# Modulation sums folded by eight transfers and GpSimd adds before one transpose

## The chip, the cores and the metric

The kernel runs on one core of one Trainium2 chip. Five engines work beside each other: TensorE (PE, matmuls; its weight loads are shown as PEld), VectorE (DVE), ScalarE (ACT), GpSimd (POOL) and SyncE (SP), which here issues nearly all DMA transfers. Each works through its own instructions in order and waits on semaphores for the others. The metric is device time in microseconds, the median of several runs.

## The reference

A transformer block with two layers on 256 tokens and 256 context tokens of width 1024. Each layer is a feed-forward network, a mixer and a second feed-forward network, each followed by a norm. The part that matters here is the modulation: for the token stream (from `c`) and for the context (from `c_ctx`), nine vectors of 1024 are computed per layer and shift, scale or gate the stages.

```python
for l in range(DEPTH):
    mods = jnp.split((jax.nn.silu(c) @ w_ada[l] + b_ada[l])[:, None, :], N_MOD, axis=-1)
    mods_c = jnp.split(jax.nn.silu(c_ctx) @ w_ada[l] + b_ada[l], N_MOD, axis=-1)
    h = post_norm(h, 0.5 * mods[2] * swiglu(modulate(h, mods[0], mods[1]), ffn1_up[l], ffn1_down[l]),
                  ln_g[l, 0], ln_b[l, 0])
    ...
def swiglu(u, w_up, w_down):
    a, v = jnp.split(u @ w_up, 2, axis=-1)
    return (jax.nn.silu(a) * v) @ w_down
```

So the modulation is a product of two vectors of 1024 with a weight matrix of 1024 by 9216 per layer, all in fp32.

## The kernel before

All large products are done in chunks. A chunk is 128 output columns: SP loads its fp32 weights into `raw`, ACT makes `w_hi` (L1331), DVE makes the rest `w_lo` (L1936), and PE multiplies hi by hi, hi by lo and lo by hi (L909 to L911), for each of eight slices of 128 inputs, 24 matmuls of 512 columns. `raw` has two slots and `w_hi` and `w_lo` have four, so that DVE makes the weights of chunk r + 4 when PE has ended chunk r, and SP loads chunk r + 6 when DVE is done with that of chunk r + 4.

The up projection of a feed-forward network (`up`) has 11 bodies of four chunks (q = 0 to 3): q = 0 and 2 are the halves that go through the silu on ACT, q = 1 and 3 the ones that DVE multiplies in (L2230), after which ACT and DVE split the product into `g_hi` and `g_lo` (L2236). The middle bodies are a loop (`Fori`). The down projection (`down`) has four bodies of eight parts (five or six slices each). In the first layer's `down` the last body is cut into context and token halves, because the norm's statistics of the first half run beside the second half.

The modulation is spread over these stages. Its 36 blocks of 512 columns are blocks 0 to 3 at the start and blocks 4 to 35 beside three `up` stages (nine each: blocks 4, 16 and 25 on) and two `down` stages (three and two). For a block SP loads four pairs of weight slices (`ada_load`, L718), and DVE multiplies and adds them, with one factor per partition, into two sums of 128 by 512 (`ada_products`: L2311 and L2314), one for each stream. These sums still lie over 128 partitions. PE turns them by eight transposes of 128 by 128 into PSUM banks 4 and 5 (`ada_columns`, L896), ACT adds up each turned square along its row by eight copies with a running sum (`ada_totals`, L1513), and DVE adds the bias and writes `mods` (`ada_add`, L1975).

In a body of `up` DVE's products of block b are placed q by q: pair 0 after the weights of q = 0, pair 1 after those of q = 1, pairs 2 and 3 around q = 2 and q = 3. PE's eight transposes for the block before stand after chunk q = 0 of that body, ACT's totals after q = 2 and DVE's addition at the end. DVE's first product of a block overwrites the sums and so waits for the transposes (`ada_turned`). In `down` the transposes and totals stand after part q = 6 of the block's own body.

One sum used `scr[4]`, the other `ada_acc1`. GpSimd has little to do: two memsets and part of the norm sums (`late_sums`) in each layer, multiplications in the last `up` stage, and two additions at the end. The order on every engine is written out by hand in the code.

## Time and profile before

| | us |
|---|---|
| median of 3 runs | 2426.55 (2426.24 to 2426.64) |
| the profiled execution, its own time | 2427.91 |
| span of the profiled execution | 2426.1 |
| PE busy | 2387.3 (98%) |
| DVE busy | 1552.4 (64%) |
| ACT busy | 1077.0 (44%) |
| POOL busy | 61.7 (3%) |

The granted TensorE clock is 0.997 of full speed over the span. Matmuls overlap, so a matmul's busy time is longer than the step from one to the next: for what a matmul costs on a busy PE, read the starts. The profile's part 4 follows the chain of work that ended last; 89% of the span lies on PE there. Idle time of an engine that is not on that chain costs nothing.

### The profile page before, as it was taken

How to read it: one execution, taken by the hardware profiler on the slowest of the kernel's cores; microseconds unless marked ns; L12 is line 12 of the kernel's file. 1: busy time of each engine (PE TensorE's matmuls, PEld its weight loads, DVE VectorE, ACT ScalarE, POOL GpSimd, SP SyncE). 2: the span in 40 equal slices, each digit the busy share in tenths (PEclk: the TensorE clock that was granted, in tenths of full speed). 3: DMA queues.
4: the chain of work that ended last, by engine and by line, in shares of the span. 5: the costliest groups of instructions: out<-in, count | busy, mean ns of one | idle time of the engine just before them, and what ended most of it. 6: DMA issues, size and time to landing. Idle time of an engine off the chain costs nothing.

```text
span 2426.1 us, 36405 instructions
## 1 busy us (share of the span) xinstructions
PE 2387.3 (98%) x13274; PEld 2058.3 (85%) x13274; DVE 1552.4 (64%) x2584; ACT 1077.0 (44%) x2178; POOL 61.7 (3%) x72
## 2 busy tenths in 40 slices
PE   7999999999999999999999999999999999999998
PEld 4888889887888778898888898888898888999998
DVE  6777567445546555568775367876566556667875
ACT  6443324434435434364343254343245346555544
POOL 0000000000000000020000000000000000001220
PEclk9999999999999999999999999999999999999999
DMA  8566354332222322326663326664434433556654
GB/s 277 177 188 190 88 181 122 87 87 70 68 63 79 96 79 62 112 79 201 187 186 99 96 83 207 177 187 138 144 101 116 110 96 104 157 141 182 192 160 134
DMA packets 519959, 321.75 MB, mean 133 GB/s; under 512 B 14054, under 2 KB 481552, under 8 KB 519824
## 3 DMA queue, kind: packets, MB, share of 16 engines
q1 hardware_dynamic: 518376, 319.57, 45.3%
q8 instruction: 85, 1.39, 0.2%
q10 hardware_dynamic: 1448, 0.38, 0.1%
q14 instruction: 50, 0.41, 0.1%
HBM read 318.85 MB, written 1.05 MB: 132 GB/s over the span
## 4 chain that ended last, share of the span: by engine, by line
PE 89%; DVE 3%; ACT 3%; issue 2%; DMA 2%; SPq 1%; POOL 0%; DVEq 0%; ACTq 0%; POOLq 0%
PE ps L909 26%; PE ps L911 25%; PE ps L910 25%; PE ps L1192 2%; PE ps L992 1%; PE ps L993 1%; PE ps L994 1%; PE ps L896 1%; PE ps L1207 1%; ACT w_hi L1331 1%; DMA raw<-in_ffn_up 1%; PE ps L1168 1%; PE ps L1224 1%; DMA raw<-in_w_in 1%; DVE w_lo L1936 1%
## 5 line engine op out<-in xcount | busy, mean ns | idle before, releaser
L909 PE MATMUL ps<-u_hi,w_hi 128*128 128x512 f32 (+2 forms) x2368 | 858.7, 363 | 2.2 <-DVE w_lo L1936 1.1
L1936 DVE TENSOR_TENSOR w_lo<-raw,w_hi 128x1024 fp32r<-128x1024 f32 (+3 forms) x432 | 490.9, 1137 | 575.1 <-ACT w_hi L1331 574.0
L911 PE MATMUL ps<-u_hi,w_lo 128*128 128x512 f32 (+2 forms) x2368 | 847.7, 358 | 0.0
L910 PE MATMUL ps<-u_lo,w_hi 128*128 128x512 f32 (+2 forms) x2368 | 847.1, 358 | 0.0
L1331 ACT ACTIVATE w_hi<-raw 128x1024 fp32r<-128x1024 f32 (+3 forms) x432 | 425.5, 986 | 887.2 <-PE ps L911 793.5
L911 PEld LDWEIGHTS ps<-u_hi,w_lo 128*128 128x128 f32 x2368 | 446.7, 189 | 65.9
L909 PEld LDWEIGHTS ps<-u_hi,w_hi 128*128 128x128 f32 x2368 | 447.0, 189 | 65.3 <-issue 1.5
L910 PEld LDWEIGHTS ps<-u_lo,w_hi 128*128 128x128 f32 x2368 | 447.2, 189 | 62.7
L909 PE MATMUL ps<-g_hi,w_hi 128*128 128x512 f32 (+1 forms) x704 | 243.8, 346 | 1.3 <-DVE scr L2271 1.3
L911 PE MATMUL ps<-g_hi,w_lo 128*128 128x512 f32 (+1 forms) x704 | 241.2, 343 | 0.0
L910 PE MATMUL ps<-g_lo,w_hi 128*128 128x512 f32 (+1 forms) x704 | 241.2, 343 | 0.0
L909 PEld LDWEIGHTS ps<-g_hi,w_hi 128*128 128x128 f32 x704 | 133.3, 189 | 17.6 <-issue 1.5
L910 PEld LDWEIGHTS ps<-g_lo,w_hi 128*128 128x128 f32 x704 | 133.4, 189 | 16.3 <-issue 0.7
L911 PEld LDWEIGHTS ps<-g_hi,w_lo 128*128 128x128 f32 x704 | 133.3, 189 | 15.5
L2314 DVE SCALAR_TENSOR_TENSOR ada_acc<-ada_in_up,cs,ada_acc 128x512 f32<-128x512 f32 x189 | 140.8, 745 | 0.0
L2314 DVE SCALAR_TENSOR_TENSOR scr<-ada_in_up,cs,scr 128x512 f32<-128x512 f32 x189 | 140.8, 745 | 0.0
L1494 ACT ACTIVATE g_hi<-scr 128x512 f32 (+1 forms) x66 | 41.8, 633 | 169.1 <-DVE scr L2230 169.1
L992 PE MATMUL ps<-u_hi,w_hi 128*128 128x256 f32 (+1 forms) x320 | 94.4, 295 | 8.4 <-DVE u_lo L2060 6.1
L1936 DVE TENSOR_TENSOR w_lo<-h,w_hi 128x1024 fp32r<-128x1024 f32 (+2 forms) x66 | 72.3, 1096 | 31.1 <-ACT w_hi L1331 30.9
L993 PE MATMUL ps<-u_lo,w_hi 128*128 128x256 f32 (+1 forms) x320 | 92.1, 288 | 0.0
L994 PE MATMUL ps<-u_hi,w_lo 128*128 128x256 f32 (+1 forms) x320 | 92.0, 288 | 0.0
L1331 ACT ACTIVATE w_hi<-h 128x1024 fp32r<-128x1024 f32 (+2 forms) x66 | 61.8, 939 | 36.7 <-PE ps L911 36.7
(304 smaller groups left out, 3051.9 us busy)
## 6 DMA issues: line engine op xcount, KB each, us to landing
raw<-in_ffn_up SPq DMA_DIRECT2D x152, 512.0 KB, 4.0
raw<-in_w_in SPq DMA_DIRECT2D x132, 512.0 KB, 3.8
ada_in_up<-in_w_ada SPq DMA_DIRECT2D x108, 512.0 KB, 4.0
raw<-in_ffn_down SPq DMA_DIRECT2D x67, 384.0 KB, 3.4
raw<-in_ffn_down SPq DMA_DIRECT2D x42, 320.0 KB, 3.2
h<-in_ffn_up SPq DMA_DIRECT2D x22, 512.0 KB, 4.4
ada_in_down<-in_w_ada SPq DMA_DIRECT2D x20, 512.0 KB, 4.0
stage<-in_w_ada SPq DMA_DIRECT2D x16, 512.0 KB, 11.5
```

Source lines behind the costliest of these rows:

```text
L896: m = pe.transpose(ps[4 + s][:, t * P:(t + 1) * P], ada_acc[s][:, t * P:(t + 1) * P], ident)
L909: pe.matmul(ps[bank][:, cols_of], wh, a_hi, start=a, stop=False)
L910: pe.matmul(ps[bank][:, cols_of], wh, a_lo, start=False, stop=False)
L911: m = pe.matmul(ps[bank][:, cols_of], wl, a_hi, start=False, stop=b)
L992: pe.matmul(ps[q][:, own], wh, u_hi[:, k, own], start=(k == 0), stop=False)
L993: pe.matmul(ps[q][:, own], wh, u_lo[:, k, own], start=False, stop=False)
L994: m = pe.matmul(ps[q][:, own], wl, u_hi[:, k, own], start=False, stop=(k == KD - 1))
L1192: m = pe.matmul(ps[NUMERATOR[t % 2][n]][:, 0:257], pw[:, n, s, t * P:(t + 1) * P], vaug[:, s, head, :], start=(s == keys[0]), stop=(s == k ...
L1331: act.activation(hi, whole, ACT.Copy).then_inc(hi_done, 1)
L1494: act.activation(g_hi[:, 2 * i + q // 2, t0:TOK], scr[2 + q // 2][:, t0:TOK], ACT.Copy).then_inc(g_hi_done, 1)
L1936: dve.tensor_tensor(lo, whole, hi.bitcast(F32), ALU.subtract).then_inc(lo_done, 1)
L2314: dve.scalar_tensor_tensor(ada_acc[s], w, by, ada_acc[s], ALU.mult, ALU.add).then_inc(ada_mul, 1)
```

## The change

The eight transposes of a block become one. When a block's products are done, SP issues eight transfers from SBUF to SBUF (`fold_acc`), each of 16 partitions: `fold[:, q, :]` gets the 16 partitions of group q, with the eight stretches of 128 columns of one partition laid on eight partitions. GpSimd adds the eight squares in three steps, 512, 256 and 128 columns wide (`fold_sums`). PE transposes the one square that is left, and DVE adds up the 16 partial sums of each column by a reduction from PSUM, then the bias as before. ACT's eight copies with sums go.

The turn moves: in `up` it stands after chunk q = 3 and no longer after q = 0 of the same body; in `down` after part q = 1 of the next body and no longer after q = 6 of the block's own. The wait of DVE's first product is for `fold_landed` and no longer for the transposes. The two sums and `fold` lie in memory below the other tiles, which a smaller scratch for dynamic DMA leaves free.

```diff
+    ada_acc = below("ada_acc", [P, 2, BLOCK], F32)
+    fold = below("fold", [P, FOLDS, P], F32)
...
-    ada_acc = [scr[4][:, :], ada_acc1[:, :]]
...
+        def fold_acc(block):
+            wait(sp, ada_turned, block - 4)
+            sp.wait_ge(ada_mul, 16 * (block - 3))
+            for q in range(FOLDS):
+                own = slice(P // FOLDS * q, P // FOLDS * (q + 1))
+                sp.dma_start(fold[:, q, :], ada_acc[own, :, :].rearrange("p s (t n) -> p (s t) n", n=P)
+                             ).then_inc(fold_landed, 16)
...
+                    if block is not None and (not isinstance(i, int) or begin < i <= begin + ADA_UP):
+                        if q == 0:
+                            fold_acc(block - begin + i - 1)
...
+                    if i == 0 and pending is not None and q == 0:
+                        fold_acc(pending)
+                    if i and block is not None and i <= ADA_DOWN[layer] and q == 2:
+                        fold_acc(block + i - 1)
...
         def ada_columns(block):
-            pe.wait_ge(ada_mul, 16 * (block - 3))
...
-            for s in range(2):
-                for t in range(4):
-                    m = pe.transpose(ps[4 + s][:, t * P:(t + 1) * P], ada_acc[s][:, t * P:(t + 1) * P], ident)
-            m.then_inc(ada_turned, 1)
+            pe.wait_ge(fold_done, block - 3)
+            pe.wait_ge(ada_ev, block)
+            pe.transpose(ps[4][:, 0:P], fold[:, 0, :], ident).then_inc(ada_turned, 1)
...
-                    if q == 0 and block is not None and (not isinstance(i, int) or begin <= i < begin + ADA_UP):
+                    if q == 3 and block is not None and (not isinstance(i, int) or begin <= i < begin + ADA_UP):
                         ada_columns(block - begin + i)
...
-                    if q == 6 and block is not None and isinstance(i, int) and i < ADA_DOWN[layer]:
-                        ada_columns(block + i)
+                    if q == 1 and block is not None and isinstance(i, int) and 0 < i <= ADA_DOWN[layer]:
+                        ada_columns(block + i - 1)
...
+                    if q == 1 and block is not None and i <= ADA_DOWN[layer]:
+                        ada_columns(block + i - 1)
                 if block is not None:
-                    pe.wait_ge(ada_totalled, block + ADA_DOWN[layer] - 4)
+                    pe.wait_ge(ada_ev, block + ADA_DOWN[layer])
...
-        def ada_totals(block):
-            act.wait_ge(ada_turned, block - 3)
-            wait(act, ada_ev, block)
-            for s in range(2):
-                for t in range(4):
-                    own = ps[4 + s][:, t * P:(t + 1) * P]
-                    m = act.activation(own, own, ACT.Copy, accum_out=ada_total[:, t, s:s + 1])
-            m.then_inc(ada_totalled, 1)
...
+        def fold_sums(first, count):
+            for block in range(first, first + count):
+                pool.wait_ge(fold_landed, 16 * FOLDS * (block - 3))
+                for step, n in enumerate((4, 2)):
+                    pool.tensor_tensor(fold[:, 0:n, :], fold[:, 0:n, :], fold[:, n:2 * n, :], ALU.add
+                                       ).then_inc(fold_half, 1)
+                    pool.wait_ge(fold_half, 2 * (block - 4) + step + 1)
+                pool.tensor_tensor(fold[:, 0, :], fold[:, 0, :], fold[:, 1, :], ALU.add).then_inc(fold_done, 1)
...
         def ada_add(block, layer):
+            dve.wait_ge(ada_turned, block - 3)
+            dve.tensor_reduce(ada_total[:, :, :], ps[4][:, 0:P].rearrange("p (r s t) -> p t s r", s=2, t=4), AXX, ALU.add
+                              ).then_inc(ada_totalled, 1)
...
             if j == 0:
-                wait(dve, ada_turned, block - 4)
+                wait(dve, fold_landed, 16 * FOLDS * (block - 4))
...
+                    if q == 2 and block is not None and 0 < i <= ADA_DOWN[layer]:
+                        ada_add(block + i - 1, block // ADA_BLOCKS)
...
-                if ada:
-                    ada_add(block + i, block // ADA_BLOCKS)
...
+            if block is not None and i <= ADA_DOWN[layer]:
+                ada_add(block + i - 1, block // ADA_BLOCKS)
```

PE in the loop of the first `up`, before: the transposes stand between chunk q = 0 (its last matmuls, L910 and L911) and the register steps that begin the next chunk.

```order
L910 MATMUL ps<-u_lo,w_hi 128x512
L911 MATMUL ps<-u_hi,w_lo 128x512
L889 REGISTER_ALU
L893 REGISTER_ALU
L896 MATMUL ps<-con,scr_78 128x128 x4
L896 MATMUL ps<-con,ada_acc_59 128x128 x4
L903 REGISTER_ALU
L909 MATMUL ps<-u_hi,w_hi 128x512
```

PE at the end of that loop's body after (L930 to L932 are the matmuls that were L909 to L911):

```order
L931 MATMUL ps<-u_lo,w_hi 128x512
L932 MATMUL ps<-u_hi,w_lo 128x512
L917 REGISTER_ALU
L918 MATMUL ps<-con,fold 128x128
L1059 REGISTER_ALU
L1059 COMPARE_AND_BRANCH
```

One transpose of `fold` stands behind the last matmul of chunk q = 3, just ahead of the loop's branch; behind chunk q = 0 there is none.

SP in the same loop before: `raw` are the chunk's weights, `ada_in_up` those of the modulation.

```order
L713 ISA [waits lo_done]
L713 DMA raw<-in_ffn_up 128x8x128
L589 ISA
L718 ISA [waits ada_mul]
L718 DMA ada_in_up<-in_w_ada 128x2x512
L713 ISA [waits lo_done]
L713 DMA raw<-in_ffn_up 128x8x128
```

SP there after (L723 is the load that was L713, L728 the one that was L718):

```order
L723 ISA [waits lo_done]
L723 DMA raw<-in_ffn_up 128x8x128
L599 ISA
L728 ISA [waits ada_mul]
L728 DMA ada_in_up<-in_w_ada 128x2x512
L599 REGISTER_ALU
L737 DMA fold<-ada_acc 128x1x128 [waits ada_mul,ada_turned]
L737 DMA fold<-ada_acc 128x1x128 x7
L723 ISA [waits lo_done]
L723 DMA raw<-in_ffn_up 128x8x128
```

The eight transfers and their two waits stand behind the first modulation load and ahead of the weight load of q = 1.

DVE at the end of a body of the first `up` and the start of the next, before (`scr_78` and `ada_acc_59` are the two sums):

```order
L2236 TENSOR_TENSOR g_lo<-scr_77,g_hi 128x512 [waits g_hi_done]
L1975 TENSOR_TENSOR mods<-ada_total,cols 128x8 [waits ada_totalled]
L1936 TENSOR_TENSOR w_lo<-raw,w_hi 128x1024 [waits chunk_used,hi_done]
L2311 TENSOR_SCALAR scr_78<-ada_in_up,cs 128x512 [waits ada_turned,ada_in0]
L2311 TENSOR_SCALAR ada_acc_59<-ada_in_up,cs 128x512
```

DVE there after (L2259, L1995, L1956 and L2334 were L2236, L1975, L1936 and L2311):

```order
L2259 TENSOR_TENSOR g_lo<-scr_79,g_hi 128x512 [waits g_hi_done]
L2000 TENSOR_REDUCE ada_total<-ps 128x8 [waits ada_turned]
L1995 TENSOR_TENSOR mods<-ada_total,cols 128x8 [waits ada_totalled]
L1956 TENSOR_TENSOR w_lo<-raw,w_hi 128x1024 [waits chunk_used,hi_done]
L2334 TENSOR_SCALAR ada_acc<-ada_in_up,cs 128x512 [waits fold_landed,ada_in0]
```

A reduction that waits for the transpose stands ahead of the bias, and the first product waits for the transfers in place of the transposes.

## Rows read from the trace of the kernel before

**Rows 1.** The page, part 1: busy time, share of the span and instructions.

```profile
PE 2387.3 (98%) x13274; PEld 2058.3 (85%) x13274; DVE 1552.4 (64%) x2584; ACT 1077.0 (44%) x2178; POOL 61.7 (3%) x72
```

**Rows 2.** Waits of PE: line waited for, us in total, times, longest.

```profile
PE ps L896 <- DVE ada_acc L2314: 0.4, 1, 0.4
```

**Rows 3.** Stretch, its us, busy of PE, PEld, DVE, ACT, POOL, clock, DMA share.

```profile
211.62:234.29 22.67, 22.67 (x106) 18.85 (x105) 17.45 (x26) 8.74 (x24) 0.00 (x0) 1.00 0.62 184
```

**Rows 4.** PE in order of time, one block's transposes: start us, us.

```profile
211.16 0.39 PE L910 MATMUL ps<-u_lo,w_hi 128*128 128x512 f32 x1
211.39 0.39 PE L911 MATMUL ps<-u_hi,w_lo 128*128 128x512 f32 x1
211.62 0.60 PE L896 MATMUL ps<-con,scr 128*128 128x128 f32 x4
212.06 0.60 PE L896 MATMUL ps<-con,ada_acc 128*128 128x128 f32 x4
...
212.96 0.40 PE L911 MATMUL ps<-u_hi,w_lo 128*128 128x512 f32 x1
```

**Rows 5.** PE in order of time around a group of four transposes.

```profile
508.50 0.39 PE L911 MATMUL ps<-u_hi,w_lo 128*128 128x512 f32 x1
...
509.62 0.39 PE L911 MATMUL ps<-u_hi,w_lo 128*128 128x512 f32 x1
```

**Rows 6.** Instructions of L896: count, ns min, median and max.

```profile
L896 PEld LDWEIGHTS ps<-con,scr x128: 137/139/143, 74.8 to 1742.0; 128*128 128x128 f32 x128
...
L896 PEld LDWEIGHTS ps<-con,ada_acc x128: 139/143/144, 75.4 to 1742.5; 128*128 128x128 f32 x128
```

**Rows 7.** DVE in order of time in the turn of rows 3.

```profile
214.24 0.48 DVE L2311 TENSOR_SCALAR scr<-ada_in_up,cs 128x512 f32<-128x512 f32 x1
...
219.34 1.23 DVE L1936 TENSOR_TENSOR w_lo<-raw,w_hi 128x1024 fp32r<-128x1024 f32 x1 [2.91 <-ACT w_hi L1331]
...
224.87 1.23 DVE L1936 TENSOR_TENSOR w_lo<-raw,w_hi 128x1024 fp32r<-128x1024 f32 x1 [0.44 <-ACT w_hi L1331]
...
230.65 0.74 DVE L2314 SCALAR_TENSOR_TENSOR ada_acc<-ada_in_up,cs,ada_acc 128x512 f32<-128x512 f32 x1
231.31 1.22 DVE L1936 TENSOR_TENSOR w_lo<-raw,w_hi 128x1024 fp32r<-128x1024 f32 x1
```

**Rows 8.** SP's DMA issues in order of time, at the start and in the turn.

```profile
3.75 0.51 SPq L702 DMA_DIRECT2D rows<-in_b_ada  x1
4.29 0.37 SPq L702 DMA_DIRECT2D rows<-in_b_in  x1
4.71 0.35 SPq L702 DMA_DIRECT2D rows<-in_ln_b  x1
...
232.70 0.37 SPq L713 DMA_DIRECT2D raw<-in_ffn_up  x1
```

**Rows 9.** DMA issues: out<-in, count, KB each, median us to landing.

```profile
raw<-in_ffn_up SPq DMA_DIRECT2D x152, 512.0 KB, 4.0
...
con<-in_consts SPq DMA_DIRECT2D x1, 64.0 KB, 1.9
```

**Rows 10.** POOL by line and shape: count, busy us, mean ns, idle before.

```profile
L1903 POOL TENSOR_TENSOR scr<-scr,scr 128x256 f32<-128x256 f32 x44 | 35.9, 818 | 97.9 <-DVE scr L2251 97.9
...
L1889 POOL TENSOR_TENSOR scr<-h 128x256 f32<-128x256 f32 x3 | 5.5, 1830 | 1010.2 <-DVE h L2118 1010.2
...
L1906 POOL TENSOR_TENSOR y_out<-y_out,shift_row 128x512 f32<-128x512 f32 x1 | 1.6, 1647 | 66.0 <-ACT y_out L1871 66.0
```

**Rows 11.** Instructions of L2271, a DVE line beside POOL's adds, as in rows 6.

```profile
L2271 DVE SCALAR_TENSOR_TENSOR scr<-scr,up_col,scr x22: 480/960/969, 2238.3 to 2353.5; 128x256 f32<-128x256 f32 x22
```

**Rows 12.** DVE in order of time: a reduction, and the last down block's last product.

```profile
58.82 0.42 DVE L1999 TENSOR_REDUCE lam_e<-lam_p 128x4 f32<-128x256 f32 x1
...
380.57 0.75 DVE L2314 SCALAR_TENSOR_TENSOR ada_acc<-ada_in_down,cs,ada_acc 128x512 f32<-128x512 f32 x1
```

**Rows 13.** PE in order of time: the pivot matmul in that norm.

```profile
390.57 1.02 PE L924 MATMUL ps<-scr,con 128*128 128x512 f32 x2
```

More of the change, by code:

```diff
@@ L48 @@
 BLOCK = 4 * P
+FOLDS = 8
 ADA_BLOCKS = N_MOD * D // BLOCK
@@ L356, in build @@
           consts, out):
-    spot = [16512]
+    spot, low = [16512], [1152]
     def at(name, shape, dtype, offset=None):
@@ L365, in at, with below @@
         return nc.alloc_sbuf_tensor_at(name, shape, dtype, offset=offset)
+    def below(name, shape, dtype):
+        offset = low[0]
+        low[0] += int(np.prod(shape[1:])) * 4
+        assert low[0] <= 16512, low[0]
+        return at(name, shape, dtype, offset)
+    ada_acc = below("ada_acc", [P, 2, BLOCK], F32)
+    fold = below("fold", [P, FOLDS, P], F32)
     h = at("h", [P, KD, TOK], F32)
@@ L555, in build @@
     ada_mul, ada_turned, ada_totalled = (sem(n) for n in ("ada_mul", "ada_turned", "ada_totalled"))
+    fold_landed, fold_half, fold_done = (sem(n) for n in ("fold_landed", "fold_half", "fold_done"))
     ln_pivot, ln_pivot_out, ln_cent, ln_sq, ln_added, ln_rest = (
@@ L773, in down @@
             block = ADA_OF.get((layer, f"down{f}"))
+            pending = ADA_OF[layer, f"up{f}"] + ADA_UP - 1 if ADA_BEGIN.get((layer, f"up{f}")) == 2 else None
             def body(i):
@@ L1449, in up @@
             t0 = t0_of(layer) if f else 0
-            block = ADA_OF.get((layer, f"up{f}"))
-            begin = ADA_BEGIN.get((layer, f"up{f}"))
             n = 3 * layer + 2 * f
@@ L1495, in body @@
                                        ).then_inc(g_hi_done, 1)
-                    if q == 2 and block is not None and (not isinstance(i, int) or begin <= i < begin + ADA_UP):
-                        ada_totals(block - begin + i)
                     if isinstance(i, int) and i == 0:
@@ L1523, in body @@
                     ahead(base, q, i, 8, down_kn(q))
-                    if q == 6 and block is not None and isinstance(i, int) and i < ADA_DOWN[layer]:
-                        ada_totals(block + i)
             body(0)
@@ L1898, in _ @@
             late_sums(3 * layer + 2)
+            if layer == 0:
+                fold_sums(ADA_OF[0, "up1"], ADA_UP)
         pool.wait_ge(up_spread, 2)
@@ L2846 @@
     from concourse.bass_utils import run_bass_kernel_spmd as _run
-    nc = _bacc.Bacc("TRN2", target_bir_lowering=False, num_devices=1)
+    nc = _bacc.Bacc("TRN2", target_bir_lowering=False, num_devices=1, dynamic_dma_scratch_size=1024)
     arrays, args = {}, []
```

11 lines of the change are left out of this document (4 added, 7 removed).

## The prediction

> **What bounds the kernel now.** I read the page's busy line first. It shows TensorE (PE) busy for 98% of the span and GpSimd (POOL) for 3% [rows 1]. The view of waits came next. It names few waits of PE on others, and the one that belongs to the modulation sums is small [rows 2]. Then I took one turn of the feed-forward loop as a window. In 22.67 us PE is busy throughout, VectorE (DVE) 17.45 us, and the granted clock is 1.00, the upper of its two levels (2.4 GHz) [rows 3]. So in the stretches that the change touches, PE is the end of the chain. What it no longer does there comes off the time, as long as nobody else becomes late.
>
> What the eight transposes of a block cost is read from starts, not from busy times, which overlap. The matmul of 512 columns ahead of them starts at 211.39 and the third one behind them at 212.96, where the usual pitch is 0.227 (211.16 to 211.39) [rows 4]. Three pitches would be 0.68 of these 1.57 us, so the eight cost 0.89. The second four start 0.44 after the first four, that is 0.11 each [rows 4]. A group of four elsewhere checks it. From 508.50 to 509.62 are 1.12 us, less 0.68 is 0.44 [rows 5]. So a group costs 0.11 for each transpose and about 0.02 in all on top. The two rows of 128 transposes each are 256, or 32 blocks of eight [rows 6].
>
> **The change part by part.**
>
> *PE.* Seven of eight transposes go, 7 x 0.11 = 0.77 us for each of 32 blocks, 24.6 us. The one that stays is priced 0.12. No lone transpose between large matmuls stands in the trace. The lower bound is the pitch of 0.11. The upper is a transpose that hides nothing of the next weight load, which takes 0.14 by the rows of the transposes [rows 6], so about 0.3 with its start. I take the value near the group of four, and the upper end would give 7 us of the gain back (0.2 x 32, rounded up).
> At one block PE also waited 0.4 us for DVE's sums before its transposes [rows 2]. There the turn now comes three chunks later, so this goes too.
>
> *SyncE (SP).* Each block adds eight transfers of 64 KB, behind a wait for the block's last product and for the turn of the block before. Queued behind that wait are the loads of `raw` and of `ada_in`. In the loop the last product ends at 231.4 (230.65 + 0.75), and the next `raw` load stood at 232.70 anyway, because it waits for the `w_lo` that starts at 231.31 [rows 7, 8]. So the wait itself is free. The eight issues are not. Two small issues in a row started 0.42 apart, two others 0.54, and one alone takes 0.37 [rows 8]. I take 8 x 0.42 = 3.4 us, with 3.0 and 4.3 as bounds. The `raw` load then starts near 235, 2.2 us late. It lands in 4.0 [rows 9], by 239, against a `w_lo` for it that started at 219.34 + 22.67 = 242.0 [rows 7] and needs ACT's copy first. That is covered. If the cover were gone, DVE would run late, not PE at once (see below).
>
> *The transfers.* From the last product to all eight landed is F. Low end: seven issues of 0.37 and the landing of 1.9 for 64 KB, 4.5 us. High end: 4.3 and the landing of 4.0 for 512 KB, 8.3 us [rows 8, 9]. I take 6.3: 3.4 of issue and 2.9 of landing, nearer to the 64 KB row. Whether a copy from SBUF to SBUF lands like one from HBM no row shows.
>
> *POOL.* Three adds of 512, 256 and 128 columns. A 512 add took 1.6 us undisturbed and a 256 one about 0.8 [rows 10], so 1.6 + 0.8 + 0.4 = 2.8. Beside a busy DVE the mean of three rose to 1.83 for 256 columns [rows 10], so up to 6 us. PE asks for the result about 19 us after the last product (231.4 to the end of the next body but the gain, 234.29 + 16.4), and F plus the adds is 7 to 14. In the loop nobody waits for it.
>
> *DVE.* It gains a reduction from PSUM per block, 0.25 us (a 256-column one took 0.42 [rows 12], an estimate by size, with 0.15 to 0.42 as bounds). It loses the waits on ACT's totals. It also shares something with POOL. An operation with two SBUF inputs that takes 0.48 alone takes a median of 0.96 beside a POOL add of 256 columns [rows 10, 11]. I price that loss c at 0.6 of POOL's time, 1.6 us per block, with 0 and 2.8 as bounds.
> The new wait of DVE is on F: its first product of the next block may not overwrite the sums before the eight have landed. That product starts at 214.24 and the last ends 17.15 later, with idle times of 2.91 and 0.44 in between that are waits for weights [rows 7]. Without them 13.8 us remain. So DVE's own circle is F + 13.8 + c = 6.3 + 13.8 + 1.6 = 21.7, against PE's new turn of 22.67 - 0.77 = 21.9. DVE is just inside, and if it is not, PE does not feel it soon. A `w_lo` made at 219.34 to 220.57 is used from 234.29 + 0.89 = 235.2, and the one that ends at 232.5 from about 246, so weights are 13.5 us or more ahead [rows 3, 7]. Nine turns in a row with products could each lose 1.5 us before PE waits, and after them two turns without products win it back.
>
> The Trainium skill, *SBUF — State Buffer*, section *Who interferes with whom*, says that of a DVE operation with two SBUF inputs and a GpSimd one the later starter is fully blocked until the earlier ends. By that c could be all of POOL's 2.8 us. The row shows less, 0.48 lost beside an add of 0.8.
> The same page, *Door 1: The DMA port swizzle*, lets a transfer from 16 partitions reach four of 16 ports, about 104 GB/s. Each of the eight reads 16 partitions, so by it 64 KB would take 0.6 us and the eight 5 us in a row, F about 7.5 as an estimate. No run here shows such a copy. By both rules together DVE's circle would be 24.1 us, 2.2 more than PE's turn, 20 after nine turns, and PE would wait 6 us in each of three stages: 2421, most of the gain gone. By one of them alone the lag stays within the lead.
>
> *ACT.* Its eight copies with sums per block go, off the path: no row of the waits has PE wait for them. Nothing is gained or lost.
>
> *The down stages.* There the turn comes three parts later, or in the first layer's last block in the split last body. That one is tight. Its last product ends at 381.3, and PE reaches the place two half-width parts after the start of the body. The pivot matmul ends at 391.6, one more half part of 2.1 follows and 0.9 is saved before it, so 392.8, 11.5 us later [rows 12, 13]. F + 2.8 is 9.1, up to 14. I put 0.5 us there. The reduction also stands in DVE's chain of that norm once: 0.4 us.
>
> **Sum.** 24.6 + 0.4 - 0.5 - 0.4 = 24.1 us less. The span goes from 2426.1 to 2402.0, the profiled execution's own 2427.91 to 2403.8. It lay 1.36 above the median of the runs, 2426.55, so the median comes to 2402.4.
>
> **The rivals.**
> 1. *The gain is smaller but real.* The lone transpose costs 0.3, or the first layer's last block waits 3 us, or a late weight now and then: 2405 to 2415. For it: no row has a lone transpose. Against: all groups of four and eight fit one price.
> 2. *The fold is so slow that DVE's circle sets the pace, and PE ends later than before.* Its place is DVE's wait for the landing in the three up stages with nine turns of products. The lag per turn is F + c - 8.1, the lead 13.5. With both at their high ends, 8.3 and 2.8, it is 3.0 a turn, 27 after nine, so PE waits 13.5 us in each of three stages, 40 in all: 2402 + 40 = 2442. It decides against the change from a lag of about 2.4, where three stalls of 8 us eat up the gain (F + c = 10.5). For it: every load of the SP queue stands behind eight issues. Against: the 64 KB row landed in 1.9, and the DMA engines are idle for 38% of the turn [rows 3].
> 3. *Nothing comes of it.* PE takes the wait for `fold_done` in place of the transposes: 2426. It needs F plus adds near 20 us in every turn, twice my sum.
>
> **How the numbers follow.** Forecast 0.76, rival 1 0.14, rival 2 0.06, rival 3 0.04. The forecast's own range is 2400.5 to 2405. To hold 8 in 10 it reaches into rival 1, whose likeliest part is the price of the lone transpose (7 us): 2400.5 to 2409. The low end is the sum without its two small losses and a transpose at 0.09 rather than 0.12. About 0.2% (5 us) is what a measurement of this kernel tells from no change. Forecast and rival 1 are beyond it, so faster 0.90, same 0.04 and slower 0.06.
>
> **What would show it.** Right: large matmuls around the lone transpose cost about 0.12 more than their pitches, a turn of 21.9 us with PE busy throughout, no row of PE waiting for `fold`, DVE's first product waiting for `fold` at most 1 to 2 us. Wrong: PE waits on `fold` or on `w_lo` in the up stages, DVE's turn above 21.9 with a growing wait on the transfers, or eight transfers that need more than 8 us from the last product.

## The result, and the profile after

The changed kernel takes 2411.37 us (median of four runs, 2410.29 to 2412.20) against 2426.43 for the kernel before beside it: 15.1 us less, a ratio of 0.9937 with a 95% interval of 0.9925 to 0.9948. The forecast was 2402.4 us, 24.1 less, and its range ended at 2409. The direction was right, and so was the price of the transposes; 9.0 us of the gain are missing. The profiled execution took 2412.2 us, its span 2410.2.

The first line of busy times of the page, which answers to [rows 1], and the window of one turn in a later feed-forward stage, which answers to [rows 3] (columns: busy us of each engine with its instructions, granted clock, DMA share, GB/s):

```profile
PE 2366.4 (98%) x13050; PEld 2035.2 (84%) x13050; DVE 1603.8 (67%) x2616; ACT 998.6 (41%) x1666; POOL 143.2 (6%) x168
1213.95:1235.85 21.90, 21.90 (x98) 18.09 (x97) 18.92 (x27) 5.70 (x8) 2.62 (x3) 1.00 0.76 204
```

A turn takes 21.90 us instead of 22.67, and PE is busy throughout. So the saving per turn is there: 0.77. The timeline of PE shows the lone transpose (columns: start, duration, engine, line, what it writes and reads):

```profile
1213.72 0.39 PE L932 MATMUL ps<-u_hi,w_lo 128*128 128x512 f32 x1
1213.95 0.27 PE L918 MATMUL ps<-con,fold 128*128 128x128 f32 x1
1213.97 0.48 PE L930 MATMUL ps<-u_hi,w_hi 128*128 128x512 f32 x1
1214.29 0.40 PE L931 MATMUL ps<-u_lo,w_hi 128*128 128x512 f32 x1
```

From 1213.72 to 1214.29 are 0.57 us where two pitches would be 0.45: the lone transpose costs 0.12 as priced, where the eight of [rows 4] cost 0.89.

**Where the 9.0 us are.** I subtracted the starts of the same large matmuls, one by one, in the changed kernel and in one without any fold (e6, below, which gains 24.1). The difference grows by 4.1 us in the first up stage, by 5.0 at the end of the first layer's first down stage, and by 0.6 at the end of the second up stage. Elsewhere it stays within 0.8. The two large places look like this.

*The first up stage.* The timelines of POOL and of PE's weight loads, in the first up stage and then in the second (in brackets: idle time before it, and what the view says ended it):

```profile
155.04 2.17 POOL L1905 TENSOR_TENSOR fold<-fold 128x512 f32<-128x512 f32 x2 [19.69 <-DMA fold<-ada_acc]
157.29 0.52 POOL L1908 TENSOR_TENSOR fold<-fold 128x128 f32<-128x128 f32 x1
...
157.94 0.14 PEld L918 LDWEIGHTS ps<-con,fold 128*128 128x128 f32 x1 [0.21 <-issue]
158.53 0.19 PEld L930 LDWEIGHTS ps<-u_hi,w_hi 128*128 128x128 f32 x1 [0.45 <-issue]
```

```profile
1231.74 0.53 POOL L1908 TENSOR_TENSOR fold<-fold 128x128 f32<-128x128 f32 x1
...
1235.39 0.19 PEld L932 LDWEIGHTS ps<-u_hi,w_lo 128*128 128x128 f32 x1
1235.62 0.14 PEld L918 LDWEIGHTS ps<-con,fold 128*128 128x128 f32 x1
```

POOL's last add ends at 157.81 and the transpose's weight load starts at 157.94, 0.13 later. In seven turns of this stage running the distance is 0.12 to 0.14, too regular for an accident: PE waits for the fold, though the view calls the idle time "issue". In the second up stage the same distance is 3.4 us and nothing waits. I call this distance, from the end of POOL's last add to the transpose's weight load, the lead. There it falls from 6.6 us in the first turn to 1.8 in the ninth, 0.6 a turn on average. The reason is VectorE's circle, the time from one block's first product to the next block's, here in the timelines of DVE and SP:

```profile
1221.70 0.75 DVE L2337 SCALAR_TENSOR_TENSOR ada_acc<-ada_in_up,cs,ada_acc 128x512 f32<-128x512 f32 x1
...
1226.87 1.23 DVE L1956 TENSOR_TENSOR w_lo<-raw,w_hi 128x1024 fp32r<-128x1024 f32 x1 [0.41 <-issue]
1229.45 2.50 DVE L2334 TENSOR_SCALAR ada_acc<-ada_in_up,cs 128x512 f32<-128x512 f32 x2 [1.36 <-DMA fold<-ada_acc]
...
1222.53 5.06 SPq L737 DMA_DIRECT2D fold<-ada_acc  x8
1227.86 0.38 SPq L723 DMA_DIRECT2D raw<-in_ffn_up  x1
```

The last product ends at 1222.45, the eight issues run from 1222.53 to 1227.59 (0.63 each), and the next block's first product starts at 1229.45: the fold takes F = 7.0 us. One block after another starts 22.4 us apart (1207.00, 1229.45, 1251.86), and PE's turn is 21.9, so PE gains 0.5 us on the fold in each turn like these.

*The end of the first layer's down stage.* The timelines of SP, ACT, DVE and PE there, and two windows behind PE's wait:

```profile
376.62 6.08 SPq L737 DMA_DIRECT2D fold<-ada_acc  x8
382.76 11.67 SPq L723 DMA_DIRECT2D raw<-in_ffn_down  x5
...
386.45 0.74 ACT L1354 ACTIVATE w_hi<-raw 128x640 fp32r<-128x640 f32 x1 [6.17 <-DMA raw<-in_ffn_down]
...
387.22 0.83 DVE L1956 TENSOR_TENSOR w_lo<-raw,w_hi 128x640 fp32r<-128x640 f32 x1 [2.67 <-ACT w_hi L1354]
...
398.53 0.96 DVE L1956 TENSOR_TENSOR u_lo<-raw,u_hi 128x768 fp32r<-128x768 f32 x1 [0.69 <-ACT u_hi L1354]
...
399.54 0.58 PE L930 MATMUL ps<-g_hi,u_hi 128*128 128x256 f32 x1 [3.04 <-DVE u_lo L1956]
```

```profile
396.00:399.50 3.50, 0.50 (x5) 0.30 (x3) 2.70 (x5) 1.88 (x3) 0.00 (x0) 0.85 0.06 19
399.50:405.00 5.50, 5.46 (x25) 5.46 (x26) 3.77 (x8) 1.56 (x3) 0.00 (x0) 0.50 0.59 163
```

The `raw` load behind the eight issues goes out at 382.76, though the `w_lo` that frees its slot ended at 378.0. ACT stands 6.17 us, every split after it is late, and PE waits 3.04 us for the last one but one. From 398.5 us, inside that wait, to 405.3 the granted clock is 0.50 (1.2 GHz). The difference to e6 is 7.8 us at the first matmul after the wait and 9.5 at the end of this stretch, so the low clock costs about 1.7 us more.

### The profile page after: what moved, and what is told of

Same layout as the page of the kernel before. It is cut to its first block, busy times and chain, and to the rows that moved or that the text cites. A ratio compares the mean times of both kernels' runs of the same rounds, so it can differ in the third digit from the quotient of the medians.

```text
span 2410.2 us, 35823 instructions
## 1 busy us (share of the span) xinstructions
PE 2366.4 (98%) x13050; PEld 2035.2 (84%) x13050; DVE 1603.8 (67%) x2616; ACT 998.6 (41%) x1666; POOL 143.2 (6%) x168
## 4 chain that ended last, share of the span: by engine, by line
PE 85%; DVE 4%; issue 3%; DMA 3%; ACT 2%; SPq 2%; POOL 0%; DVEq 0%; ACTq 0%; POOLq 0%
PE ps L930 25%; PE ps L932 25%; PE ps L931 24%; PE ps L1215 2%; PE ps L1013 1%; PE ps L1014 1%; PE ps L1015 1%; SPq L737 1%; DVE ada_acc L2337 1%; PE ps L1230 1%; DVE w_lo L1956 1%; PE ps L1191 1%; ACT w_hi L1354 1%; PE ps L1247 1%; DMA ada_in_up<-in_w_ada 1%
## 5 line engine op out<-in xcount | busy, mean ns | idle before, releaser
L930 PE MATMUL ps<-u_hi,w_hi 128*128 128x512 f32 (+2 forms) x2368 | 858.8, 363 | 3.2 <-issue 1.6
L932 PE MATMUL ps<-u_hi,w_lo 128*128 128x512 f32 (+2 forms) x2368 | 847.6, 358 | 0.0
L1956 DVE TENSOR_TENSOR w_lo<-raw,w_hi 128x1024 fp32r<-128x1024 f32 (+3 forms) x432 | 490.5, 1137 | 461.9 <-ACT w_hi L1354 455.5
L930 PEld LDWEIGHTS ps<-u_hi,w_hi 128*128 128x128 f32 x2368 | 447.5, 189 | 69.5 <-issue 3.9
L932 PEld LDWEIGHTS ps<-u_hi,w_lo 128*128 128x128 f32 x2368 | 447.3, 189 | 66.0
L2337 DVE SCALAR_TENSOR_TENSOR ada_acc<-ada_in_up,cs,ada_acc 128x512 f32<-128x512 f32 x378 | 262.5, 756 | 0.8 <-DMA ada_in_up<-in_w_ada 0.7
L930 PE MATMUL ps<-g_hi,w_hi 128*128 128x512 f32 (+1 forms) x704 | 244.1, 347 | 1.7 <-DVE scr L2294 1.3
L932 PE MATMUL ps<-g_hi,w_lo 128*128 128x512 f32 (+1 forms) x704 | 241.2, 343 | 0.0
L930 PEld LDWEIGHTS ps<-g_hi,w_hi 128*128 128x128 f32 x704 | 133.3, 189 | 18.9 <-issue 2.4
L932 PEld LDWEIGHTS ps<-g_hi,w_lo 128*128 128x128 f32 x704 | 133.3, 189 | 15.5
L1905 POOL TENSOR_TENSOR fold<-fold 128x512 f32<-128x512 f32 x64 | 66.6, 1041 | 982.6 <-DMA fold<-ada_acc 980.1
L1956 DVE TENSOR_TENSOR w_lo<-h,w_hi 128x1024 fp32r<-128x1024 f32 (+2 forms) x66 | 72.4, 1098 | 30.6 <-ACT w_hi L1354 30.4
L2334 DVE TENSOR_SCALAR ada_acc<-ada_in_up,cs 128x512 f32<-128x512 f32 x54 | 61.8, 1185 | 43.3 <-DMA fold<-ada_acc 43.3
```

The lines of the kernel that those rows point to most:

```text
L930: pe.matmul(ps[bank][:, cols_of], wh, a_hi, start=a, stop=False)
L932: m = pe.matmul(ps[bank][:, cols_of], wl, a_hi, start=False, stop=b)
L1905: pool.tensor_tensor(fold[:, 0:n, :], fold[:, 0:n, :], fold[:, n:2 * n, :], ALU.add).then_inc(fold_half, 1)
L1956: dve.tensor_tensor(lo, whole, hi.bitcast(F32), ALU.subtract).then_inc(lo_done, 1)
L2334: dve.tensor_scalar(ada_acc[:, s, :], w, by, None, ALU.mult).then_inc(ada_mul, 1)
L2337: dve.scalar_tensor_tensor(ada_acc[:, s, :], w, by, ada_acc[:, s, :], ALU.mult, ALU.add).then_inc(ada_mul, 1)
```

## The experiments

Two theories for the first stage. **W**: PE waits for the fold's result, because VectorE's circle is longer than PE's turn and the lead there is used up at once. **L**: the loss is PE's own, at the loop's end. Two for the end of the first layer. **Q**: the weight load waits behind eight issues in SP's queue. **D**: VectorE's own chain (reduction, POOL's adds) is late. "Before" is the kernel before, run beside each. The last two columns are the losses against e6, by the starts of the same matmuls in the profiled executions. The ratios' intervals reach about 3 us to each side, so smaller differences between two runs rest on these two columns, each from one execution and good to about 0.2 us.

| run | median us | before | difference | ratio (95%) | first up stage | end of first layer |
|---|---|---|---|---|---|---|
| changed kernel | 2411.37 | 2426.43 | -15.1 | 0.9937 (0.9925 to 0.9948) | 4.1 | 5.0 |
| e1 turn mid | 2411.68 | 2427.20 | -15.5 | 0.9937 (0.9924 to 0.9951) | 6.1 | 3.8 |
| e2 split issue | 2409.00 | 2427.20 | -18.2 | 0.9921 (0.9907 to 0.9935) | 3.9 | 1.8 |
| e3 two accumulators | 2407.53 | 2427.20 | -19.7 | 0.9918 (0.9905 to 0.9932) | 0.9 | 4.9 |
| e4 spread | 2407.21 | 2427.20 | -20.0 | 0.9917 (0.9903 to 0.9930) | 2.0 | 4.1 |
| e5 e3 + e4 + e2 | 2404.04 | 2426.30 | -22.3 | 0.9908 (0.9892 to 0.9923) | -0.1 | 1.6 |
| e6 no fold | 2402.22 | 2426.30 | -24.1 | 0.9898 (0.9883 to 0.9913) | 0 | 0 |
| e7 turn later | 2414.29 | 2426.30 | -12.0 | 0.9951 (0.9937 to 0.9964) | 8.4 | 3.7 |
| e8 no adds | 2406.65 | 2426.30 | -19.7 | 0.9917 (0.9904 to 0.9931) | -0.1 | 3.6 |
| e9 first fold early | 2407.45 | 2427.00 | -19.6 | 0.9918 (0.9905 to 0.9932) | -0.1 | 3.6 |
| e10 circle longer | 2435.03 | 2427.00 | +8.0 | 1.0031 (1.0022 to 1.0040) | 10.7 | 3.3 |
| e11 two queues | 2406.98 | 2427.00 | -20.0 | 0.9914 (0.9901 to 0.9928) | -0.1 | 4.8 |
| e12 two, five, one | 2405.17 | 2427.41 | -22.2 | 0.9912 (0.9895 to 0.9928) | 0.2 | 3.6 |

Not every difference in the last column comes from the edits. In the changed kernel, e1, e3, e4, e7, e8, e9 and e11 PE's long wait at the end of the first layer is the same, 3.04 or 3.05 us, but the clock after it is not. Here is the window from 396 to 400 us in e3 and in e9:

```profile
396.00:400.00 4.00, 4.00 (x19) 4.00 (x20) 3.15 (x6) 1.35 (x3) 0.00 (x0) 0.50 0.48 135
```

```profile
396.00:400.00 4.00, 4.00 (x27) 4.00 (x26) 2.56 (x5) 1.31 (x3) 0.00 (x0) 0.72 0.73 194
```

The granted clock is 0.50 for 6.8 us in the changed kernel, e3 and e11, which lose 5.0, 4.9 and 4.8 there, and for 3.4 us in e1, e4, e7, e8 and e9, which lose 3.8, 4.1, 3.7, 3.6 and 3.6. So about 1.2 us of this column is the length of the low stretch, which none of the edits explains.

**e1: the transpose away from the loop's end**

```diff
-  chunk(base + q + 4 * i, ...)
-  if q == 3 and ...: ada_columns(block - begin + i)
+  chunk(base + q + 4 * i, ..., after_k=4 if turn else None, then=lambda: ada_columns(block - begin + i))
```

> The changed kernel, with the transpose of the three up stages moved from behind the last chunk's last matmul to behind k = 4 of that chunk, nine large matmuls (2.0 us) earlier and away from the loop's end. Theory W: in the first up stage PE waits for POOL's last add (the transpose's weight load starts 0.13 us after that add ends, turn after turn), because VectorE's circle of 22.45 us is longer than PE's 21.91. Then moving the transpose changes nothing or costs a little: the stalls of about 0.55 a turn stay, PE stands 2.0 us further ahead of the fold once, 2411 to 2414 us. Theory L: the loss is the matrix engine's own, at the branch back to the loop's head with a transpose and its waits right ahead of it. Then the stalls go and 4 us come off: about 2407 us.

Same time, and the first stage loses 6.1 us, 2.0 more, as W has it. (1.2 of the 6.1 lie in a stretch at a granted clock of 0.50, 114.0 to 117.4 us, behind PE's first wait of 2.1.) With the transpose in the middle of a chunk the view of PE's waits in that stage also names the right engine:

```profile
PE ps L918 <- POOL fold L1908: 3.5, 5, 2.1
```

L has fallen.

**e2: four issues, a weight load, four issues**

```diff
-  if i and ... and q == 2: fold_acc(block + i - 1)
+  if i == DOWN_BODIES - 1 and q in (2, 3): fold_acc(block + i - 1, range(4 * (q - 2), 4 * (q - 1)))
```

> The changed kernel, with the eight issues of the first layer's last block put four behind one weight load and four behind the next, so that the load between them goes out about 2.5 us earlier. Theory Q: at the end of the first layer's first feed-forward PE waits 3.0 us because the load of raw stands behind eight issues (6.1 us), so ACT's and VectorE's splits come 2.6 us late, and the granted clock falls to 0.50 after that wait. Then the wait falls below 1 us, the clock stays at 1.00 there, and 4 to 5 us come off: 2406.5 to 2408. Rival D: the wait comes from VectorE's own chain (the reduction, POOL beside it) or from PE's earlier arrival. Then wait and clock stay and it is 2411 to 2412.

SP's timeline, and PE after its longer wait:

```profile
375.50 2.48 SPq L737 DMA_DIRECT2D fold<-ada_acc  x4
378.03 0.59 SPq L723 DMA_DIRECT2D raw<-in_ffn_down  x1
378.71 2.47 SPq L737 DMA_DIRECT2D fold<-ada_acc  x4
...
396.87 0.39 PE L933 MATMUL ps<-g_hi,u_hi 128*128 128x256 f32 x1 [1.63 <-DVE u_lo L1959]
397.09 0.28 PE L934 MATMUL ps<-g_lo,u_hi 128*128 128x256 f32 x1
```

The loss at that place falls from 5.0 to 1.8. The wait is shorter (1.6, where I expected under 1, and another 0.6 that e6 has too), and the clock is 1.00 throughout, so of the 3.2 us that come back about 1.7 had been the clock. Q holds; the first stage is as before (3.9), so the two losses are apart from each other.

**e3: a second accumulator**

```diff
-  if j == 0: wait(dve, fold_landed, ...)
+  if j == 2: wait(dve, fold_landed, ...)
   # products of j < 2 go to ada_half; the first two of j == 2 read ada_half and write ada_acc
```

> The changed kernel, with a second accumulator: the first eight products of a block go to a tile of their own, and the ninth and tenth carry the sums over into the tile that the transfers read. VectorE waits for the eight transfers at its ninth product, not at its first. Theory W: the circle no longer holds the 7.0 us of the fold, the last product comes earlier, PE's waits in the first up stage go, 4 us off: about 2407 us, more if the last weight load of the first layer's block gets free too. Theory L: nothing changes for PE: 2411.

4 us off, as W has it, and the first stage loses 0.9. DVE's first pair of products no longer waits for the transfers, nor does it lie beside POOL (0.88 instead of 2.50):

```profile
173.10 0.88 DVE L2335 TENSOR_SCALAR ada_half<-ada_in_up,cs 128x512 f32<-128x512 f32 x2
```

The end of the first layer stays at 4.9.

But the circle hardly gets shorter, though the wait for the landing has gone from its start: in the second up stage the blocks still start 22.0 to 22.3 us apart in most turns. VectorE now stands for weights instead, later in the same turn:

```profile
178.62 1.23 DVE L1957 TENSOR_TENSOR w_lo<-raw,w_hi 128x1024 fp32r<-128x1024 f32 x1 [3.31 <-ACT w_hi L1355]
```

ACT's `w_hi` for it had stood 5.87 us for a `raw` load that went out at 172.99, behind the eight issues (167.71 to 172.80). In the changed kernel ACT stands as long in every turn of this kind (5.36 us at 1231.75), where in the kernel before, in the turn of [rows 3], it stood for PE and not for `raw`. So the eight issues lengthen the circle on two paths, the landing and the weight load behind them. What e3 gains is mostly the lead: 1.9 us at the second block, where it was 0.05.

**e4: the transfers read every eighth partition**

```diff
-  own = slice(P // FOLDS * q, P // FOLDS * (q + 1))
+  own = slice(q, P, FOLDS)
```

> The changed kernel, with each of the eight transfers reading every eighth partition instead of 16 neighbouring ones (the sum over partitions is the same). If the 5.1 us of the eight issues (0.63 each, against 0.37 to 0.54 of other issues) are set by the rate at which 16 neighbouring partitions can be read (64 KB in 0.64 us is 102 GB/s), issues fall to about 0.42 each, the fold from 7.0 to about 5.3 us, VectorE's circle to 20.7, below PE's 21.9, and the stalls of the first up stage go; the load held up by the eight issues comes some 2 us earlier as well: 2403 to 2407 us. If the issues themselves take 0.63 whatever they read, nothing changes: 2411.

The time came out at the edge of what the first theory had (2407), for another reason than it gave. The eight issues take what they took, by e4's timeline of SP:

```profile
1238.79 5.04 SPq L737 DMA_DIRECT2D fold<-ada_acc  x8
```

Only the landing is shorter, by the view of DMA issues of the changed kernel and of e4 (the last number is the median us from issue to landing):

```profile
fold<-ada_acc SPq DMA_DIRECT2D x256, 64.0 KB, 2.4
```

```profile
fold<-ada_acc SPq DMA_DIRECT2D x256, 64.0 KB, 2.0
```

F falls from 7.0 to 6.6 and the circle from 22.4 to 22.1. A fold that is 0.4 us shorter gives 2 us back in the first stage.

**e5: e3, e4 and e2 together**

> The changed kernel with three edits at once: the second accumulator, the transfers that read every eighth partition, and the eight issues of the first layer's last block put four behind each of two weight loads. Theory W with Q: the stalls of the first up stage (4.2 us) and most of the stall with its clock drop at the end of the first layer (3 to 4 of 5.2 us) are apart from each other and add up: 7 to 8 us below the changed kernel, 2403 to 2405 us where the kernel before is 2427. If the two losses share a cause it is no better than the better one, 2407.

22.3 us less than the kernel before: the gains add up, the first stage loses nothing, the end of the first layer 1.6. This version beats both kernels.

**e6: no fold at all**

```diff
-  pe.wait_ge(fold_done, block - 3)
+  pe.wait_ge(ada_mul, 16 * (block - 3))
   # no transfers, no adds, no wait of DVE on them; fold is a tile of zeros
```

> The changed kernel without the fold: no transfer, no add of POOL, VectorE's products wait for nothing, and TensorE transposes a tile of zeros once a block at the same place (the modulation sums are left out, everything else is computed). It measures what the transposes alone are worth. If the prediction's price is right (0.77 us for each of 32 blocks, 24.6, and 0.4 of a wait, less 0.4 for the reduction in the norm's chain) and all that was lost is the fold's doing, it is 24 to 25 us below the kernel before: 2402.5 to 2403.5 where before is 2427.2. Rival: part of the loss is TensorE's or VectorE's own (a loop end that costs, or VectorE's norm chain at the end of the first layer that holds PE back whatever SP does): 2405 to 2408.

24.1 us less. So the transposes are worth what the prediction said, and all that is missing is the fold's doing. At the end of the first layer PE waits only 0.7 us (5.27 of 6.00 busy) and the clock stays up:

```profile
390.00:396.00 6.00, 5.27 (x42) 4.86 (x41) 4.33 (x9) 2.67 (x5) 0.00 (x0) 1.00 0.36 94
```

**e7: the turn of the first stage one chunk later**

```diff
-  if q == 3 ...: ada_columns(block - begin + i)          # PE; DVE's ada_add at the body's end
+  if q == 0 ...: ada_columns(block - begin - 1 + i)      # PE; DVE's ada_add behind q == 1
```

> The changed kernel, with the turn of the first up stage one chunk (5.5 us) later: the transpose behind the first chunk of the next turn, VectorE's reduction behind that turn's second chunk. VectorE's circle stays as long as it is. Theory W: PE meets the fold's result with 5.5 us of slack, which a circle 0.5 us longer than PE's turn uses up over nine turns only (0.5 x 9 = 4.5), so the stalls go although the circle is still the longer one: about 4 us below the changed kernel, 2407. Rival: the circle sets the pace by another way too (weights, the products' own wait) and the stalls come back at w_lo: 2410 to 2412.

Slower by 3 us than the changed kernel: my expectation was wrong, the rival's numbers were nearer, and its place was not `w_lo` either. PE's waits in that stage:

```profile
PE ps L918 <- DVE mods L1997: 6.9, 7, 1.1
```

The transpose may not overwrite the bank before DVE has summed the block ahead. I had moved that sum from DVE's idle time (while the fold is under way) to among its products, so it came into the circle, which grew from 22.4 to 23.2 us, and PE ran into it by another semaphore.

**e8: without POOL's adds**

```diff
-  pe.wait_ge(fold_done, block - 3)
+  pe.wait_ge(fold_landed, 16 * FOLDS * (block - 3))      # and no adds on POOL
```

> The changed kernel without POOL's adds: the transpose takes one of the eight parts as it landed (the sums over seven of eight partition groups are left out). It measures what the adds cost: 2.7 us between the landing and the transpose, and the slowing of VectorE beside them (the pair of products 2.5 us instead of 0.96). Theory W: the circle falls by about 1.5 to 20.9 and PE's place comes 2.7 us later than the result: the stalls of the first up stage go, the stall at the end of the first layer stays (its cause is SP's): 2406.5 to 2408. If the adds cost VectorE nothing, the circle stays at 22.4 and half of the stalls come back in the later turns: 2409.

The time is as expected, and again only half of the reason. The pair of products beside which the adds lay is 0.88 instead of 2.50:

```profile
1244.21 0.88 DVE L2328 TENSOR_SCALAR ada_acc<-ada_in_up,cs 128x512 f32<-128x512 f32 x2 [1.30 <-DMA fold<-ada_acc]
```

But DVE then stands 1.54 us for ACT's next `w_hi` (the weight load of e3 again), and the stretch from first to last product is mostly 15.1 to 15.3 us, where it was 15.4 to 15.5: the adds cost the circle 0.3, not 1.5. What cures the first stage is that the result is there 2.7 us earlier.

**e9: the very first fold ahead of three weight loads in SP's queue**

```diff
   for j in range(4): ada_load(ada_in_up, block, j, ...)   # body 1, behind its second load
+  fold_acc(block)                                         # and no longer in body 2
```

> The changed kernel, with the eight issues of the very first folded block moved up in SyncE's queue, from behind three weight loads (issued at 77.6 us, though the sums are complete at 64.8) to ahead of them. Theory of the lead: VectorE's circle is 0.5 us longer than PE's turn in all three up stages, and PE stalls only where the lead over the fold's result is used up. In the first stage the lead is gone after one turn because the first fold lands at 85.6 and the second block's products start 2.6 us later than before. With the early issue they start near 83.0, the lead at the second block is 2.6 us more, and the stalls begin some five turns later: 2 to 3 of the 4.2 us come back, 2408.5 to 2409.5. If the stalls come from the circle alone whatever the lead, nothing changes: 2411.

```profile
64.66 5.19 SPq L737 DMA_DIRECT2D fold<-ada_acc  x8
...
242.92 0.52 POOL L1909 TENSOR_TENSOR fold<-fold 128x128 f32<-128x128 f32 x1
...
244.18 0.14 PEld L919 LDWEIGHTS ps<-con,fold 128*128 128x128 f32 x1
```

The issues go out at 64.66 instead of 77.61. The lead at the second block is 4.9 us and falls by 0.65 a turn on average to 0.4 at the last (0.74 in the turn shown). The whole loss of the stage is gone, more than I expected, with the circle as long as ever in the later turns. I had reckoned with 2.6 us more lead. The second block's first product does start 2.7 us earlier (82.94), but its products also take 15.1 us where they took 16.5 beside POOL's adds for the first block, and its own eight issues 5.05 where they took 5.95. So PE stalls only where the lead is used up.

**e10: 0.96 us more in the circle**

```diff
+  if j == 2 and 0 in es:
+      for s in range(2): dve.tensor_scalar(ada_half[:, s, :], stage2[...], cs[...], None, ALU.mult)
```

> The changed kernel, with two more products of 512 columns per block on VectorE (results thrown away, 0.48 us each, 0.96 in the circle). Theory of the lead: the first stage stalls 0.96 us more in each of eight turns, 7.7 us, and the two other up stages, which lose 0.5 a turn from a lead of 6.6 to 6.8 and so never stall now, lose 1.46 a turn, 11.7 in eight turns, and stall for about 5 us each: 17 to 18 us in all, 2428 to 2430, no better than the kernel before. Rival: VectorE's idle times inside the products (waits for weights) take up the 0.96: 2411 to 2415.

2435 us, 8.0 slower than the kernel before and so 23.1 behind the changed kernel (8.0 + 15.1, each against the kernel before beside it). The lead in the second up stage falls by 1.3 a turn and ends in the sixth. The waits of PE over the whole span now hold 16 for the fold:

```profile
PE ps L919 <- POOL fold L1909: 9.4, 16, 1.1
...
PE ps L931 <- DVE scr L2254: 5.0, 2, 2.5
```

The first stage loses 10.7 (I expected 11.8), the two others 8.6 and 7.1 (I expected 5 each). Most of the difference is in the second row: VectorE is late into the next down stage too, 2.5 us each time. After the first of these waits the granted clock is also 0.50 from 1313.5 to 1316.9 us.

**e11: four issues on SP's queue, four on ACT's**

```diff
+  for part in range(4, FOLDS): act.dma_start(fold[:, part, :], ada_acc[own, :, :]...)   # ACT, before its g_hi of q == 3
```

> The changed kernel, with four of the eight transfers of the up stages' blocks issued on ScalarE's queue, where ScalarE waits for VectorE anyway, and four on SyncE's. If the 5.1 us from the first to the last issue are the price of one queue's issues (0.63 each), the fold falls from 7.0 to about 4.5 us, the circle to 20 us, below PE's 21.9, and the first stage's stalls go: 2406.5 to 2408 (the end of the first layer stays as it is). If the transfers themselves set the pace (64 KB in 0.64 us, 102 GB/s, from 16 neighbouring partitions), the fold stays above 6.5 us, and it is 2409 to 2412.

```profile
144.00 2.53 ACTq L1522 DMA_DIRECT2D fold<-ada_acc  x4
...
144.05 2.76 SPq L737 DMA_DIRECT2D fold<-ada_acc  x4
...
149.78 1.52 DVE L2346 TENSOR_SCALAR ada_acc<-ada_in_up,cs 128x512 f32<-128x512 f32 x1
```

Each queue takes 0.63 to 0.69 an issue, both at once. DVE's first product starts as soon as its own `w_lo` is done (148.64 + 1.23) and waits for nothing; the lead grows from the second turn on. The next block's first product starts 5.6 to 5.8 us after the last one in the first turns (I expected F of 4.5) and the circle is 21.0 to 21.2 (I expected 20). ACT's `w_hi` no longer stands for `raw` there, since only four issues are ahead of the load. So the 5.1 us were one queue's.

**e12: two, five and one**

> The kernel of e5, with the eight issues of the first layer's last block put two, five and one behind three weight loads instead of four and four, so that the first of these loads goes out when its slot is free (0.9 us earlier) and the second about as before or a little earlier. Theory Q: PE's waits of 2.2 us in all at the end of the first layer are the rest of the same delay (without any fold they were 0.7), and fall by about 0.9 us: 2403 us. Rival D: they come from POOL's adds and the reduction in VectorE's chain, stay at 2.2, and the time stays at 2404.

Neither theory. The waits for `u_lo` are gone, but another stands in their place:

```profile
PE ps L922 <- POOL fold L1912: 3.1, 1, 3.1
```

The eighth transfer now lies behind a weight load in the same queue and lands 4.0 us after its issue (377.96 to 381.99; the median is 2.0). POOL's adds end at 385.6 instead of 382.9, and PE waits for them: 3.6 lost in place of 1.6, a part of it in a stretch at a granted clock of 0.50 (386.0 to 389.4 us).

## Why the prediction was wrong

**What PE no longer does: right.** 24.6 was predicted for the transposes, and with the small terms 24.1 to 24.6; e6 measures 24.1. The lone transpose costs 0.12.

**The first up stage: the step that failed is "PE asks for the result about 19 us after the last product ... in the loop nobody waits for it", together with "DVE is just inside, and if it is not, PE does not feel it soon".** Two things in it were wrong.

The circle was priced at 21.7 against a turn of 21.9, and is 22.4. F was 7.0 where I took 6.3: the eight issues take 0.63 each where I took 0.42 from pairs of issues [rows 8]; my upper bound for them, 4.3, was too low as well, since 5.1 were measured. The products and their waits take 15.4, which is my 13.8 + 1.6, but by two errors that cancel, which is luck: without POOL's adds the stretch is 15.1 to 15.3 (e8), not 13.8, since 1.5 us of standing for `w_hi` remain in it, and the adds cost 0.3 of it, not 1.6. So 0.2 us on the safe side became 0.5 on the wrong side.

Then the lead. I looked at the weights, which are 13.5 us ahead, as what would feel a slow circle. The nearest one to feel it is the transpose itself, whose lead is 19 less F and the adds, 9.9 by my own numbers. And 19 was read in a settled turn of the kernel before, where the transposes came 2.7 us after the last product. At the second block of the first stage they came 0.05 us after it: that is what its wait of 0.4 us [rows 2] said, and I booked that row as a gain. Such a start alone does not bring the stalls. The other two up stages began as close in the kernel before (0.05 and 0.18 us); in the changed kernel PE asks 16.4 and 16.6 us after the first block's last product there, and the leads fall from 6.6 to 1.8 and from 6.8 to 3.0 without a stall. What only the first stage has is the late first fold: its issues stand behind three weight loads (77.61, with the sums complete at 64.8), and the second block starts 2.6 us later than before. PE asks 10.8 us after that block's last product (102.19 to 112.96), and its lead is 0.05. From there the fold's results come 22.5 us apart, 0.6 more than PE's turn, and over seven turns that is 4.1 us. e9 shows that the late start decides it, e3, e4 and e11 that an earlier start of the products after the fold brings back half of it to all, and e10 that 0.96 us more would have cost 23 us. That is rival 2's circle, with a price in between: it was held to be decided from a lag of 2.4 a turn, and 0.5 was enough to lose a sixth of the gain.

**The end of the first layer: the step that failed is the term of 0.5 us there.** I named the place as tight, and put the risk on the fold's result, which was in time (POOL's adds end at 387.16, the transpose's weight load starts at 387.80). What was late is the `raw` load behind the eight issues. I had found it 2.2 us late but covered in a turn of the up loop. Even there ACT stands for it in the changed kernel (5.36 us), and the `w_lo` just comes in time because VectorE is late itself. I did not ask again in the down stage, where the load starts 4.8 us late and nothing covers it. With the clock's fall this cost 5.0, or 3.6 to 4.1 where the low stretch was half as long (e2 gives 3.2 of the 5.0 back with nothing but the issues' order changed).

**The rest.** 24.1 - 4.1 - (5.0 - 0.5) - 0.6 = 14.9, and 15.1 were measured. The 0.6 at the end of the second up stage, where PE waits 0.4 us for DVE's product (L2253), was not tried on its own. It is gone in the kernels with a shorter circle (e3, e4, e5, e8, e11, e12) and there in e1, e2 and e9, which have the old circle (0.6, 1.2 and 0.8); e7, which has the old circle in that stage too, is the exception.

The Trainium skill, *SBUF — State Buffer*, section *Door 1: The DMA port swizzle*, has about 104 GB/s for a transfer from 16 neighbouring partitions, and F of about 7.5 was an estimate from it. The trace has just that rate (64 KB in 0.63 us are 104 GB/s) and an F of 7.0. Yet e4, which reads partitions from all over, has the same issues, and e11 doubles the rate with two queues: the number agrees, and the reach of the partitions is not what set it here.

Section *Who interferes with whom* of the same page of the Trainium skill says that whichever operation issues first gets the shared ports and the other is fully blocked, and it counts `tensor_scalar`, the operation of these products, among those that can be in each other's way with GpSimd. Beside adds of 2.17 us a pair of products took 2.50 instead of 0.88 (e3, e8), so 1.6 of 2.17 were lost on these instructions, most of the rule's size, and still only 0.3 on the circle. Who gives way the rows do not bear out: the first product took 1.62 instead of 0.48 though it starts 0.05 us ahead of POOL's add (1229.45 and 1229.50), and the add took 1.29, where one with VectorE idle took 1.27 (at 384.53).

**What stays open.** What sets the 0.63 us of an issue in a row; the last 1.6 us at the end of the first layer (e12 only exchanged one wait for another); why the clock is at 0.50 for 6.8 us in some executions and for 3.4 in others after the same wait; which of the two paths, the landing or the weight load, sets the circle in which turn.

## What to carry to other kernels

When work moves off the bounding engine into a side circle (compute, transfer, add, hand back), compare that circle's length with the bounding engine's turn, and then list every hand-over point with its own lead, the smallest first, at the worst turn (the first ones) rather than at a settled one. A small wait in the profile of before at such a point is a sign that the lead is zero there; without a wait the starts have to be read. And an issue adds its time to everything behind it in that queue at each place where it stands, so it can lengthen the circle by the loads behind it as well as by its own landing: ask for the cover anew at each stage.

## What the runs showed of the hardware

- Transfers from SBUF to SBUF of 64 KB took 0.63 us each to issue one behind the other on one queue, where single issues take 0.37, whether they read 16 neighbouring partitions or every eighth (5.06 and 5.04 us for eight), and landed 2.4 and 2.0 us after their issue. Two queues issued at that rate side by side (2.53 and 2.76 us for four).
- Around the end of a wait of PE of 3.04 us the granted clock fell to 0.50, for 6.8 us in the changed kernel and for 3.4 us after a wait of the same length in e9. At the same place it fell for 3.4 us after a wait of 1.85 us (e10) and stayed at 1.00 after one of 1.63 (e2).
- A wait of the weight load on another engine's semaphore can show as "issue": the sign is a constant distance (0.12 to 0.14 us here, turn after turn) between the end of one instruction and the start of the other.
